# An RWKV-7 recurrence with the chunks of each 128-token block exchanged for one head: whole-array transposes, centring of the image tokens moved, some products on GpSimd

## The diff under test

Within each block of 128 tokens the two chunks change places for one head of the pair: one chunk of every block is now a crossed one (new CHUNK), and the arrays are laid out so from the load on. A turn then is five transposes of 128x128 blocks. Loads of r, k, v, z and the store of y are split into six transfers, four of which move runs of 64 tokens (256 bytes); the low-rank projections of rates read their tokens exchanged. The values of the image are multiplied by the centring matrix as they are turned, as are the loaded states, so that ScalarE writes the image's outputs and their squares straight from PSUM, and only the prompt's outputs go through the centring matmul. Two products of VectorE (kk times iclr, in two directions, and kr times r) and the copies of the chunk ends go to GpSimd. In crossed steps of the chain, matmuls of straight and crossed placement are issued alternately; in others the copy of the old state goes behind the matmuls of W. oc and osq get two buffers. ORDER is a new list of the same pieces (and "ends"), not shown.

```diff
-    CHUNK = [0, 1, 6, 7, 8, 2, 3, 4, 5, 9]
+    CHUNK = [0, 2, 5, 7, 9, 1, 3, 4, 6, 8]
...
+    at_unit = lambda h, c: at_chunk(2 * (c // 2) + (h ^ crossed(c)))
+    STRAIGHT, PAIRS = ((0, 2), (2, 5)), NC // 2
...
-        o, oc, osq = sb("e_o", [P, T]), sb("e_oc", [P, T]), sb("e_osq", [P, T])
+        o = sb("e_o", [P, LP])
+        oc, osq = two("oc"), two("osq")
...
+                def pieces(dst, src):
+
+                    split = lambda a, lo, hi, w: a[:, lo * P:hi * P].rearrange("p (m w t) -> p m w t", w=2, t=C)[:, :, w, :]
+                    for h, hh in enumerate(HEADS):
+                        for part, (lo, hi) in enumerate(STRAIGHT):
+                            if part == h:
+                                yield dst[hh, lo * P:hi * P], src[hh, lo * P:hi * P]
+                            else:
+                                for w in range(2):
+                                    yield split(dst[hh, :], lo, hi, w), split(src[hh, :], lo, hi, 1 - w)
+
                 def load_row(n, j):
                     dst = {"r": r, "k": k, "v": v, "z": z}[n]
-                    sp.dma_start(dst[:, :], rows["rkvz".index(n), ch(j), :]).then_inc(s_l[n], 16)
+                    for to, part in pieces(dst[:, :], rows["rkvz".index(n), ch(j), :]):
+                        sp.dma_start(to, part).then_inc(s_l[n], 16)
...
-                    sp.dma_start(A["y_d"][ch(i), :], oc[:, :]).then_inc(s_y, 16)
+                    for to, part in pieces(A["y_d"][ch(i), :], oc[i % 2][:, :]):
+                        sp.dma_start(to, part).then_inc(s_y, 16)
...
+                def settled():
+
+                    if po_.here():
+                        po.wait_ge(po_.sem, po_.here())
+
+                def bonus_in(j):
+                    wait(dv_, "kr", j, 1)
+                    po.wait_ge(s_l["r"], ROW * (j + 1))
+                    if j >= 3:
+                        wait(dv_, "y", j - 3)
+                    settled()
+                    po_.did(nc.gpsimd.tensor_tensor(bon[j % 3][:, :], kr[:, :], r[:, :], MUL), ("bonus_in", j))
+
+                def key_rate(j, d):
+                    wait(dv_, "took", "spread", j - PREP, 1)
+                    for h in range(2):
+                        wait(ac_, "took", "lora", j, 1, h)
+                    if j:
+                        wait(dv_, "b", j - 1, d)
+                    settled()
+                    po_.did(nc.gpsimd.tensor_tensor(rb[d][:, :], kk[:, :], ic[d][:, :], MUL), ("b0", j, d))
+                def ends(j, d):
+
+                    wait(ac_, "exp", j, d)
+                    if j >= 3:
+                        wait(dv_, "S", j - 3, CS - 2)
+                    at = C - 1 if d == 0 else 0
+                    end = ab[j % 3][:, 1, d, :].rearrange("p (m w t) -> p m w t", w=2, t=C)[:, :, :, at]
+                    out = pcd[j % 3][:, d * NC:(d + 1) * NC].rearrange("p (m w) -> p m w", w=2)
+                    for h, hh in enumerate(HEADS):
+                        for part, (lo, hi) in enumerate(STRAIGHT):
+                            its = end[hh, lo:hi, :]
+                            settled()
+                            po_.did(nc.gpsimd.tensor_copy(out[hh, lo:hi, :], its if part == h else its[:, :, ::-1]), ("end", j, d))
+                walk({"ends": ends, "b0": key_rate, "bonus_in": bonus_in})
...
-                                    last = mm(bank[h][half_of(h, c), n * P:(n + 1) * P], src[d][hh, at_chunk(c)], ab[i % 3][hh, :, d, at_chunk(c)])
+                                    last = mm(bank[h][half_of(h, c), n * P:(n + 1) * P], src[d][hh, at_unit(h, c)], ab[i % 3][hh, :, d, at_unit(h, c)])
...
-                def turned(bank, src):
-
-                    for n in range(5):
-                        for g in range(2):
-                            c = CHUNK[5 * g + n]
-                            for h, hh in enumerate(HEADS):
-                                last = mm(bank[h][half_of(h, c), at_chunk(n)], src[hh, at_chunk(c)], eye2[hh])
-                    return last
+                def turned(piece, src):
+
+                    pair_free(*piece)
+                    for n in range(PAIRS):
+                        block, out = src[:, n * P:(n + 1) * P], flat_pair(piece)[:, n * P:(n + 1) * P]
+                        if piece[0] == "V" and n < PAIRS - 1:
+                            last = mm(out, block, center)
+                        else:
+                            last = nc.tensor.transpose(out, block, ident)
+                    pe_.did(last, piece)
...
-                def from_values(i, n):
-
-                    for t, (s, d, m, c, q) in enumerate(STEPS[n]):
+                crossing = lambda n: crossed(STEPS[n][0][3]) == 1
+
+                def from_values(i, n, t):
+                    if n < CS and t < len(STEPS[n]):
+                        s, d, m, c, q = STEPS[n][t]
                         for h in range(2):
                             hh = half_of(h, c)
                             mm(ps[hh, WU, at_chunk(q)], unit_of(kn[i % 2][:, 0, d, :, :], h, c), unit_of(V[i % 2], h, c), t == 0, False)
...
-                def old_state(i, n):
-
-                    chains = [x for x in STEPS[n] if has_state(*x[0:3:2]) and has_next(*x[0:3:2])]
-                    for t, (s, d, m, c, q) in enumerate(chains):
-                        tiles(ps[:, SS, at_chunk(q)], eye2, S_at[:, n, q, :], t == 0, False)
+                def old_state(n, s, d, m, q, h):
+                    if has_next(s, m):
+                        mm(ps[HEADS[h], SS, at_chunk(q)], eye2[HEADS[h]], S_at[HEADS[h], n, q, :], q == 0, False)
+
+                def from_keys(i, s, d, m, c, q):
+                    if has_next(s, m):
+                        for h, hh in enumerate(HEADS):
+                            mm(ps[hh, SS, at_chunk(q)], unit_of(Kt[i % 2][:, d, :, :], h, c), unit_of(V[i % 2], h, c), False, False)
...
-                    old_state(i, n)
                     rest = [x for x in STEPS[n] if has_state(*x[0:3:2])]
                     for s, d, m, c, q in rest:
                         for h, hh in enumerate(HEADS):
-                            last = mm(ps[half_of(h, c), WU, at_chunk(q)], ab[i % 3][hh, 0, d, at_chunk(c)], S_at[hh, n, q, :], False, q == rest[-1][4])
+                            if crossing(n):
+                                old_state(n, s, d, m, q, h)
+                            last = mm(ps[half_of(h, c), WU, at_chunk(q)], ab[i % 3][hh, 0, d, at_unit(h, c)], S_at[hh, n, q, :], False, q == rest[-1][4])
                     pe_.did(last, ("W", i, n))
+                    if not crossing(n):
+                        for s, d, m, c, q in rest:
+                            for h in range(2):
+                                old_state(n, s, d, m, q, h)
 
                 def solved(i, n):
                     wait(ac_, "W", i, n)
                         for h in range(2):
                             hh = half_of(h, c)
                             last = mm(ps[hh, WU, U_AT + q * C:U_AT + (q + 1) * C], unit_of(Q[i % 2][:, d, :, :], h, c), W_sb[hh, q, :])
+                        if crossing(n) and q < len(STEPS[n]) - 1:
+                            from_keys(i, s, d, m, c, q)
                     pe_.did(last, ("U", i, n))
                     if n == 0:
                         for d in range(2):
                             wait(ac_, "took", "tk", i, d)
-                    for s, d, m, c, q in STEPS[n]:
-                        if has_next(s, m):
-                            for h, hh in enumerate(HEADS):
-                                mm(ps[hh, SS, at_chunk(q)], unit_of(Kt[i % 2][:, d, :, :], h, c), unit_of(V[i % 2], h, c), False, False)
+                    for s, d, m, c, q in STEPS[n][len(STEPS[n]) - 1 if crossing(n) else 0:]:
+                        from_keys(i, s, d, m, c, q)
...
-                    from_values(i, n + 1)
+                    later = not crossing(n) and not crossing(n + 1)
+                    if not later:
+                        from_values(i, n + 1, 0)
+                        if not crossing(n):
+                            for t in (1, 2):
+                                from_values(i, n + 1, t)
                     rest = [x for x in STEPS[n] if has_next(*x[0:3:2])]
-                    for s, d, m, c, q in rest:
+                    for t, (s, d, m, c, q) in enumerate(rest):
+                        if crossing(n):
+                            from_values(i, n + 1, t + 1)
                         for h, hh in enumerate(HEADS):
                             last = mm(ps[hh, SS, at_chunk(q)], unit_of(Bt[i % 2][:, d, :, :], h, c), U_sb[half_of(h, c), n, q, :], False, q == rest[-1][4])
                     pe_.did(last, ("S", i, n))
+                    if later:
+                        for t in range(3):
+                            from_values(i, n + 1, t)
...
-                                    last = tiles(bank[g][:, at_chunk(n)], S_at[:, step, q, :], ab[i % 3][:, 1, d, at_chunk(c)], (n, d) == (0, 0), False)
```

(133 more changed lines are left out.)

2 lines of the change are left out of this document (1 added, 1 removed), and 25 rows, old and new, of the table ORDER.

## The program it belongs to

```python
def step(S, inp):
    r_t, w_t, k_t, v_t, a_t, b_t = inp
    sa = jnp.einsum("bhvk,bhk->bhv", S, a_t)
    S = S * w_t[:, :, None, :] + sa[..., :, None] * b_t[..., None, :] + v_t[..., :, None] * k_t[..., None, :]
    return S, jnp.einsum("bhvk,bhk->bhv", S, r_t)
...
kk = kk / jnp.maximum(jnp.sqrt(jnp.sum(kk * kk, axis=-1, keepdims=True)), 1e-12)
k_dir = heads(k[None] * (1.0 + (iclr - 1.0) * k_a))
o_f, s_f = _wkv7_scan(r_h, decay_h[0], k_dir[0], v_h, -kk, kk * iclr_h[0], s0_f, False)
o_b, s_b = _wkv7_scan(r_h, decay_h[1], k_dir[1], v_h, -kk, kk * iclr_h[1], s0_b, True)
o = o_f + o_b
mean = jnp.mean(o, axis=-1, keepdims=True)
var = jnp.mean(jnp.square(o - mean), axis=-1, keepdims=True)
o = (o - mean) * lax.rsqrt(var + GN_EPS)
```

## Baseline

| what | value |
|---|---|
| time, median of 3 | 2734.82 us (2725.95 to 2735.99) |
| profiled execution, its own time | 2740.22 us |
| span of its profile | 2738.4 us, 69980 instructions |
| PE / DVE / ACT / POOL busy over the span | 2512.5 / 1663.1 / 722.5 / 281.3 us |
| scores of the triangular systems (e_F) first and last written by the joins | 1755.9 us, 2526.3 us |
| 16 DMA engines, 2000 to 2100 us | 0.16 busy, 44 GB/s |

### Its profile

How to read it: one execution, slowest core, us unless ns; L and a number is a source line. 1 busy time by engine, 2 the same in 40 slices (tenths; PEclk the granted TensorE clock), 3 DMA queues, 4 the chain that set the end, 5 groups by cost and what they waited for, 6 DMA issues and landing times. The chain is left out here.

```text
span 2738.4 us, 69980 instructions
## 1 busy us (share of the span) xinstructions
PE 2512.5 (92%) x31930; PEld 1703.9 (62%) x31930; DVE 1663.1 (61%) x2501; ACT 722.5 (26%) x1298; POOL 281.3 (10%) x294
## 2 busy tenths in 40 slices
PE   6999999989999959999999997589999998998799
PEld 2777777743543534356777775488787777877443
DVE  4555555659999840244554444678888788786101
ACT  3100010012122100220000011556665665663100
POOL 2444444400000000100000000000000000000000
PEclk9999999999999979999999999699999999999699
DMA  6233333612222126532333331101111111110351
GB/s 215 81 101 105 91 110 92 211 33 72 77 69 85 39 100 215 203 96 75 113 112 118 107 116 68 48 22 48 44 39 48 38 49 38 38 47 17 128 188 54
DMA packets 180381, 242.96 MB, mean 89 GB/s; under 512 B 22472, under 2 KB 127256, under 8 KB 178933
## 3 DMA queue, kind: packets, MB, share of 16 engines
q1 hardware_dynamic: 167890, 194.97, 22.7%
q0 software_dynamic: 11552, 43.27, 4.2%
q10 hardware_dynamic: 644, 0.24, 0.0%
HBM read 184.95 MB, written 53.49 MB: 87 GB/s over the span
## 5 line engine op out<-in xcount | busy, mean ns | idle before, releaser
L105 PE MATMUL ps<-hT_sum,hS 128*128 128x320 f32 x768 | 217.1, 432 | 0.0
L105 PEld LDWEIGHTS ps<-hT_sum,hS 128*128 128x128 f32 x768 | 143.5, 190 | 55.9
L105 PE MATMUL ps<-m_w,m_y 128*128 128x320 f32 (+1 forms) x496 | 165.1, 488 | 0.0
L105 PE MATMUL ps<-hT,hw 128*128 128x320 f32 x512 | 149.6, 436 | 6.3 <-DVE hT L113 6.3
L105 PE MATMUL ps<-f_w,f_y 128*128 128x512 f32 x320 | 140.6, 601 | 9.9 <-DMA f_y<-scratch_y_d 9.1
L105 PEld LDWEIGHTS ps<-m_w,m_y 128*128 128x128 f32 x496 | 94.0, 191 | 63.1 <-issue 35.6
L105 PEld LDWEIGHTS ps<-hT,hw 128*128 128x128 f32 x512 | 98.0, 192 | 47.3 <-issue 7.3
L105 PEld LDWEIGHTS ps<-f_w,f_y 128*128 128x128 f32 x320 | 61.5, 193 | 88.6 <-issue 77.5
L105 PE MATMUL ps<-m_o,m_y 128*128 128x320 f32 (+2 forms) x416 | 114.8, 432 | 0.0
L119 ACT ACTIVATE m_w<-ps 128x320 f32<-128x320 f32 (+1 forms) x34 | 15.9, 469 | 339.9 <-PE ps L105 339.9
L105 PE MATMUL ps<-hsd,conv_room 128*128 128x512 f32 x224 | 100.3, 594 | 4.5 <-DVE hsd L116 4.2
(11 more groups left out here) (321 smaller groups left out, 5637.7 us busy)
## 6 DMA issues: line engine op xcount, KB each, us to landing
hw<-in_hy_w_in SPq DMA_DIRECT2D x64, 512.0 KB, 5.6
scratch_rkvz_d<-m_w POOLq DMA_DIRECT2D x64, 320.0 KB, 2.8
m_room<-in_ada_w SPq DMA_DIRECT2D x24, 512.0 KB, 6.8
scratch_vx_d<-hot POOLq DMA_DIRECT2D x32, 320.0 KB, 5.6
conv_room<-scratch_vx_d SPq DMA_DIRECT2D x8, 1280.0 KB, 9.4
aw<-in_ada_w SPq DMA_DIRECT2D x8, 1024.0 KB, 18.8
f_w<-in_rw_w_o SPq DMA_DIRECT2D x32, 256.0 KB, 4.3
m_x<-in_rw_w_k SPq DMA_DIRECT2D x6, 1024.0 KB, 5.8
```

The lines of the kernel that those rows point to most:

```text
L105: return nc.tensor.matmul(out, lhsT, rhs, start=first, stop=last)
```

## On the chip

Change in run time: +1.5%.

The changed kernel took 2772.36 us (median, 2769.33 to 2777.83), against 2731.16 us before (median of four executions, the three of the table above and one more): ratio 1.0153, 95% interval 1.0123 to 1.0183, slower by 41 us. Its profiled execution spans 2767.6 us with 64895 instructions, 5085 fewer than before.

A forecast was written before the change was run, and what follows sets the result against it. TensorE was taken as the nearest limit (90.2 of 100 us busy): centring about 1 us and alternation 2.4 us make 3.4 us a pair, 54 us over 16 pairs, three quarters of it 40 us, giving 2694 us (2650 to 2738).

The forecast's parts named there:

- a sum of engine times only: Whole kernel: TensorE's savings in the scan, 3.4 us a pair, 54 us over 16 pairs, three quarters reaching the end: 40 us.
- The other side: Path from rates to scores: split loads and GpSimd's slower product lose 2 us a pair beyond the gain, about 2765 us; slower 0.16.
- The products on GpSimd: Scan: VectorE loses three products of 0.82 us a pair; GpSimd, idle before, takes about 5 us a pair.
- The alternation: Crossed chain steps, matmuls on old state and W: 0.3 us a meeting, two in each of four steps, 2.4 us a pair.
- Centring: TensorE's centring matmuls in the scan: shrinking from 640 to 128 columns saves about 1 us a pair.

## Review

### Why the prediction was wrong

The prediction was 2694 us, 40 us faster; the kernel became 41 us slower.

**The main cause is SyncE's queue.** Each row array is moved in six pieces, and SyncE takes about 4.3 us to issue six, where one whole transfer took 0.3 to 0.4 us. The store of y and the load of z stand ahead of the next keys in that queue, and in the new ORDER the states' transfers too, so in one pair the keys' load left 5.4 us after it could have (2139.40 instead of 2133.96). ScalarE waited 3.4 us a pair for it, TensorE 2.4 us for the squares of the keys, and the granted clock fell to 0.66 on average for 5 us behind such a wait. With the keys' load put ahead in the queue and nothing else changed, the kernel took 2714.88 us instead of 2772.36: 57 us, 4.8 us for each of the 12 pairs that waited, more than the whole loss. An estimate from the trace of the changed kernel comes close: TensorE's 12 waits are 29.1 us, and a clock of 0.95 over the 590 us with these waits is worth about 29 us more.

**The step that failed: a sum of engine times only.** The prediction counted what TensorE and VectorE are relieved of, 40 us at the end, and put the split transfers at nothing in that sum. Four row loads and a store in six pieces are 30 issues a pair, about 21 us of SyncE's time in a period of about 50, and they are issued in a fixed order; one whole transfer for each would be about 2 us. The DMA engines were 0.15 to 0.16 busy before and 0.17 after, which tells nothing of the engine that issues.

**The other side was named, at 2765 us, but with another mechanism.** It said that split loads and slower products on GpSimd would lengthen the path from rates to scores. The split transfers made the loss through their place in the queue ahead of the keys: with all pieces kept and only their order changed, the loss was gone. The products on GpSimd cost 5.5 to 12 us in all (below). That 2765 lies near 2772 is luck.

**The products on GpSimd.** The change moves three products a pair from VectorE to GpSimd; the prediction took these 2.5 us off VectorE as free. But operations of VectorE that met a GpSimd product ended some 0.68 us behind it: 817 ns became 1492 on average, 875 became 2040. That gave back about 3.1 us of VectorE's time a pair, and with the three products put back on VectorE the lengths were 818 and 873 again. The medians then fell by 12 us in the changed kernel, 6 us in one with one transfer for each row (and the exchange left out), 5.5 us in one with the keys' load first; each is small against its interval, all point the same way. In the traces of the kernel with the keys' load first, without and with the products put back, 4.8 of these 5.5 us lie ahead of the first join of the triangular systems and 0.5 between the joins, though the products are spread over all pairs; why is not known. The Trainium skill, page SBUF — State Buffer, section "SBUF: two separate sides", says that VectorE and GpSimd share a pair of ports as an exclusive lock, which an operation of VectorE with two SBUF inputs needs too, and that the loser waits for the whole instruction. The trace agrees: the stretched operations read two SBUF tensors, and VectorE's ended 0.68 us behind GpSimd's end, 45 times of 45.

**The alternation was mis-sized.** The change issues matmuls of straight and crossed placement alternately in the crossed steps of the chain. The prediction gave that 2.4 us a pair, 38 us in all, from a step without crossing, in which the two groups of matmuls do follow each other (0.35 us from start to start). In a crossed step of the kernel before, they started 0.03 us apart without being alternated. With the alternation undone in the kernel with the keys first, and the old state put back ahead of W in the other steps, the time rose from 2714.88 to 2722.78 us: 8 us for both, with touching intervals.

**What held.** Centring, with 128 columns left of 640 in its own matmul, went from 1.45 us a pair of TensorE's busy time (5.8 us in four) to 0.42, 1 us a pair as said; its share of the end was not measured alone. With the keys' load first the kernel is 16 us faster than before (0.9945), with the products back as well 21 us (0.9925): once the queue was out of the way the direction was the forecast one, at 16 of its 40 us. That the terms of the sum made these 16 us is not shown: a new ORDER came with them and was not tried by itself.

Where the rest of the 40 us went stays open. VectorE is busier with the keys' load first, 88.23 us of 100 against 81.90 in the kernel before; whether it stops the rest was not tried by itself.

### What to carry to other kernels

Count issues per queue as you count operations per engine: when a transfer is split, multiply its issue time and look which load stands behind it in the same queue, and whether its consumer has that much slack. A load that is needed next goes ahead of a store that nobody waits for. Before an edit is credited with overlapping two groups of matmuls, look for a place in the trace of before where they could overlap already.

### What the runs showed of the hardware

- The issue of one piece of 64 partitions in runs of 256 bytes or longer took SyncE 0.61 us at the median (0.47 to 2.01 over 480 pieces), a whole row of 128 partitions 0.32 us (keys) and 0.43 us (r) at the median in the kernel before. Time went with the number of transfers, not with bytes or runs: of the six pieces of the keys, one with 64 runs of 1536 bytes and one with 192 runs of 256 bytes both took 0.61 us at the median.
- Two groups of 64x64 matmuls in different quadrants, issued one behind the other in a crossed step of the kernel before, started 0.03 us apart (2148.43 and 2148.46) and ran interleaved.
- A GpSimd product of 128x640 alone took 1.54 us. An operation of VectorE with two SBUF inputs that started during one ended 0.68 us behind it (45 of 45 in the changed kernel), while the two predicated copies out of PSUM that started during one took their usual 0.88 and 0.89 us.
- After 3.2 us without work TensorE's clock was granted at 0.66 on average from 2147 to 2152 us, and it was 1.00 from 2152 to 2160 us.
